# Weight matrices laid out on the host in contiguous 256-column blocks

**Trace summary.** How to read it: one execution, slowest core, us unless ns; L and a number is a source line. 1 busy time by engine, 2 the same in 40 slices (tenths; PEclk the granted TensorE clock), 3 DMA queues, 4 the chain that set the end, 5 groups by cost and what they waited for, 6 DMA issues and landing times.

```text
span 4976.7 us, 64175 instructions; the slowest of 8 cores (4907.0 to 4976.7 us)
## 1 busy us (share of the span) xinstructions
PE 3772.9 (76%) x25184; PEld 2216.8 (45%) x25184; DVE 1300.3 (26%) x2294; ACT 1345.3 (27%) x3046; POOL 345.6 (7%) x332
## 2 busy tenths in 40 slices
PE   0179766664858999889896399677785899999994
PEld 0035444452424444444442177334443555655651
DVE  0121355556221121212022300322232122122123
ACT  0221233334331121203022411433344122122133
POOL 1000000000001111111111000000000010000000
PEclk9889877786979999999998698555577899999996
DMA  9835544551437869786866224000023354565552
GB/s 159 91 38 68 63 58 56 65 63 21 53 43 94 96 85 103 86 102 76 100 85 75 31 38 52 1 1 1 1 27 42 47 73 62 74 77 66 67 63 80
DMA packets 578470, 308.88 MB, mean 62 GB/s; under 512 B 19936, under 2 KB 573888, under 8 KB 578176
## 3 DMA queue, kind: packets, MB, share of 16 engines
q0 software_dynamic: 563584, 283.78, 47.6%
q1 hardware_dynamic: 14592, 21.01, 1.5%
HBM read 579.03 MB, written 10.17 MB: 118 GB/s over the span
## 4 chain that ended last, share of the span: by engine, by line
PE 55%; DVE 13%; ACT 13%; DMA 11%; issue 6%; another core or an unknown queue 1%; DVEq 0%; ACTq 0%; POOL 0%; SPq 0%; POOLq 0%
PE ps L211 55%; ACT SCR L214 7%; DMA RING<-wgu 7%; ACT HBraw L214 6%; DMA RING<-wmod 3%; DVE X L407 3%; DVE HBraw L572 3%; DVE HBraw L834 2%; DVE SCR L387 2%; DVE HBraw L635 1%; DVE SCR L374 1%; DVE HBraw L632 1%; DMA yT<-SCR 0%; DVEq L85 0%
## 5 line engine op out<-in xcount | busy, mean ns | idle before, releaser
L211 PE MATMUL ps<-HBraw,RING 128*128 128x352 bf16 (+5 forms) x11136 | 1808.7, 327 | 347.4 <-ACT HBraw L214 279.8
L211 PEld LDWEIGHTS ps<-HBraw,RING 128*128 128x128 bf16 (+1 forms) x11136 | 1042.3, 99 | 1107.0 <-issue 396.7
L211 PE MATMUL ps<-UBraw,RING 128*128 128x352 bf16 (+2 forms) x5760 | 983.4, 325 | 115.4 <-ACT SCR L214 93.2
L211 PEld LDWEIGHTS ps<-UBraw,RING 128*128 128x128 bf16 x5760 | 517.6, 98 | 580.2 <-issue 251.0
L407 DVE TENSOR_TENSOR X<-X,SCR 128x352 f32<-128x352 f32 (+2 forms) x672 | 368.1, 548 | 739.0 <-ACT SCR L214 739.0
L211 PE MATMUL ps<-UBraw,HBraw 128*128 128x288 bf16 (+1 forms) x2480 | 338.2, 303 | 266.1 <-DVE HBraw L599 251.3
L214 ACT ACTIVATE SCR<-ps,MOD 128x16 f32<-128x16 f32 (+4 forms) x960 | 387.8, 446 | 523.4 <-DVE X L407 310.7
L214 ACT ACTIVATE SCR<-ps 128x352 f32<-128x352 f32 (+2 forms) x264 | 127.2, 482 | 1309.7 <-PE ps L211 1309.7
L464 DVE TENSOR_TENSOR UBraw<-ps,SCR 128x352 bf16<-128x352 f32 (+2 forms) x264 | 144.4, 547 | 1281.4 <-PE ps L211 1281.4
L211 PEld LDWEIGHTS ps<-UBraw,HBraw 128*128 128x128 bf16 x2480 | 234.1, 110 | 358.5 <-issue 269.7
L214 ACT ACTIVATE HBraw<-HBraw 64x256 f32<-64x256 f32 (+7 forms) x528 | 191.0, 389 | 392.0 <-DVE HBraw L834 363.2
(11 more groups left out here) (69 smaller groups left out, 1581.7 us busy)
## 6 DMA issues: line engine op xcount, KB each, us to landing
RING<-wmod POOLq DMA_DIRECT2D x96, 1024.0 KB, 14.6
RING<-wgu POOLq DMA_DIRECT2D x88, 1024.0 KB, 10.2
RING<-wdn POOLq DMA_DIRECT2D x80, 512.0 KB, 5.7
RING<-wpw POOLq DMA_DIRECT2D x24, 1024.0 KB, 10.6
RING<-wqkv POOLq DMA_DIRECT2D x10, 1024.0 KB, 9.9
X<-xT SPq DMA_DIRECT2D x4, 2368.0 KB, 23.6
yT<-SCR SPq DMA_DIRECT2D x16, 528.0 KB, 2.7
RING<-wo POOLq DMA_DIRECT2D x8, 1024.0 KB, 9.4
```

The source lines that it names most:

```text
L211: return PE.emit(nc.tensor.matmul(out, lhsT=lhsT, rhs=rhs, start=start, stop=stop, **kw))
```

**Old kernel.**

| what | us |
|---|---|
| median of 2 runs | 5288.51 |
| the two runs | 5185.80 and 5391.23 |
| the profiled execution, its own time | 4977.77 |
| its span (slowest core) | 4976.7 |
| TensorE matmuls busy | 3772.9 (76%) |
| ScalarE busy | 1345.3 (27%) |
| VectorE busy | 1300.3 (26%) |
| GpSimd busy | 345.6 (7%) |
| weight queue, share of the 16 DMA engines | 47.6% |

**Task.**

```python
def swiglu(h, w_gu, w_down):
    g, u = jnp.split(h @ w_gu, 2, axis=-1)
    return (jax.nn.silu(g) * u) @ w_down

# each layer i of 2
mod = jax.nn.silu(c) @ p['w_mod'][i] + p['b_mod'][i]
sh1, sc1, g1, sh2, sc2, g2 = jnp.split(mod, 6, axis=-1)
h = modulate(rms_norm(x, p['norm_mix'][i]), sh1, sc1)
# i = 0: y = conv_module(h, ...)      i = 1: y = windowed attention with w_qkv, w_o
x = x + g1[:, None, :] * y
h = modulate(rms_norm(x, p['norm_ffn'][i]), sh2, sc2)
x = x + g2[:, None, :] * swiglu(h, p['w_gu'][i], p['w_down'][i])
```

**Modification.** The host stores each weight matrix as a list of blocks, each block with its partition first, so that the 16 rows of 256 float32 values that go to one partition are 16 KB in one run (for the down projection, 8 rows and 8 KB, of which the last group of each layer uses 4 KB). Before, the 16 rows were a row of 256 values each, 1 KB, cut from a matrix 2048 to 12288 columns wide. The loads on the chip keep their number, their order, their bytes, their destination and their semaphores.

```diff
-    wmod = dt_in("wmod", (2, D, 6 * D))
-    wpw1 = dt_in("wpw1", (D, 2 * D))
...
-    wgu = dt_in("wgu", (2, D, 2 * DFF))
-    wdn = dt_in("wdn", (2, DFF, D))
+    wmod = dt_in("wmod", (96, 128, KC, 256))
+    wpw1 = dt_in("wpw1", (16, 128, KC, 256))
...
+    wgu = dt_in("wgu", (88, 128, KC, 256))
+    wdn = dt_in("wdn", (96, 128, GRP, 256))
...
-        def wblock(name, W, r0, nk, c0, ncols):
-            src = W[r0:r0 + nk * 128, c0:c0 + ncols].rearrange("(k p) c -> p k c", p=128)
-            plan.append((name, nk, ncols, src))
+        def wblock(name, Wt, blk, nk):
+            plan.append((name, nk, 256, Wt[blk, :, 0:nk, :]))
...
-            wblock(f"mod0_{b}", wmod[0], 0, KC, 256 * b, 256)
+            wblock(f"mod0_{b}", wmod, b, KC)
...
-                    wblock(f"gu{li}_{j}", wgu[li], 0, KC, 256 * j, 256)
+                    wblock(f"gu{li}_{j}", wgu, 44 * li + j, KC)
...
-                    wblock(f"dn{li}_{G}_{b}", wdn[li], j0 * 128, j1 - j0, 256 * b, 256)
+                    wblock(f"dn{li}_{G}_{b}", wdn, (li * 6 + G) * 8 + b, j1 - j0)
...
+    def tile_w(W, nl):
+        N = W.shape[1]
+        return np.ascontiguousarray(W.reshape(nl, KC, 128, N // 256, 256).transpose(0, 3, 2, 1, 4).reshape(nl * (N // 256), 128, KC, 256))
```

More of the change, by code:

```diff
@@ L106, in build_nc @@
     identf = dt_in("identf", (128, 128))
-    wmod = dt_in("wmod", (2, D, 6 * D))
-    wpw1 = dt_in("wpw1", (D, 2 * D))
-    wpw2 = dt_in("wpw2", (D, D))
-    wqkv = dt_in("wqkv", (D, 2560))
-    wo = dt_in("wo", (D, D))
-    wgu = dt_in("wgu", (2, D, 2 * DFF))
-    wdn = dt_in("wdn", (2, DFF, D))
+    wmod = dt_in("wmod", (96, 128, KC, 256))
+    wpw1 = dt_in("wpw1", (16, 128, KC, 256))
+    wpw2 = dt_in("wpw2", (8, 128, KC, 256))
+    wqkv = dt_in("wqkv", (10, 128, KC, 256))
+    wo = dt_in("wo", (8, 128, KC, 256))
+    wgu = dt_in("wgu", (88, 128, KC, 256))
+    wdn = dt_in("wdn", (96, 128, GRP, 256))
     yT = dt_out("yT", (D, NQ))
@@ L232, in build_nc @@
         plan = []
-        def wblock(name, W, r0, nk, c0, ncols):
-            src = W[r0:r0 + nk * 128, c0:c0 + ncols].rearrange("(k p) c -> p k c", p=128)
-            plan.append((name, nk, ncols, src))
+        def wblock(name, Wt, blk, nk):
+            plan.append((name, nk, 256, Wt[blk, :, 0:nk, :]))
         for b in range(16):
-            wblock(f"mod0_{b}", wmod[0], 0, KC, 256 * b, 256)
+            wblock(f"mod0_{b}", wmod, b, KC)
         for c in range(16):
-            wblock(f"pw1_{c}", wpw1, 0, KC, 256 * c, 256)
+            wblock(f"pw1_{c}", wpw1, c, KC)
         for b in range(16, 48):
-            wblock(f"mod0_{b}", wmod[0], 0, KC, 256 * b, 256)
+            wblock(f"mod0_{b}", wmod, b, KC)
         for b in range(8):
-            wblock(f"pw2_{b}", wpw2, 0, KC, 256 * b, 256)
+            wblock(f"pw2_{b}", wpw2, b, KC)
         for li in range(2):
             if li == 1:
-                wblock("kv_k", wqkv, 0, KC, 2048, 256)
-                wblock("kv_v", wqkv, 0, KC, 2304, 256)
+                wblock("kv_k", wqkv, 8, KC)
+                wblock("kv_v", wqkv, 9, KC)
                 for b in range(8):
-                    wblock(f"q_{b}", wqkv, 0, KC, 256 * b, 256)
+                    wblock(f"q_{b}", wqkv, b, KC)
                 for b in range(8):
-                    wblock(f"wo_{b}", wo, 0, KC, 256 * b, 256)
+                    wblock(f"wo_{b}", wo, b, KC)
             ngrp = (NFF + GRP - 1) // GRP
@@ L257, in build_nc @@
                 for j in range(j0, j1):
-                    wblock(f"gu{li}_{j}", wgu[li], 0, KC, 256 * j, 256)
+                    wblock(f"gu{li}_{j}", wgu, 44 * li + j, KC)
                     if li == 0:
-                        wblock(f"mod1_{j}", wmod[1], 0, KC, 256 * j, 256)
+                        wblock(f"mod1_{j}", wmod, 48 + j, KC)
                         if j == NFF - 1:
                             for b in range(NFF, 48):
-                                wblock(f"mod1_{b}", wmod[1], 0, KC, 256 * b, 256)
+                                wblock(f"mod1_{b}", wmod, 48 + b, KC)
                 for b in range(8):
-                    wblock(f"dn{li}_{G}_{b}", wdn[li], j0 * 128, j1 - j0, 256 * b, 256)
+                    wblock(f"dn{li}_{G}_{b}", wdn, (li * 6 + G) * 8 + b, j1 - j0)
         ring = {"next_pf": 0, "next_use": 0, "free": [None, None, None], "load": {}, "hold": None}
@@ L977, in _host_inputs @@
     ohrel[bk, np.arange(255)] = 1.0
+    def tile_w(W, nl):
+        N = W.shape[1]
+        return np.ascontiguousarray(W.reshape(nl, KC, 128, N // 256, 256).transpose(0, 3, 2, 1, 4).reshape(nl * (N // 256), 128, KC, 256))
+    w_dn = f(inp["w_down"])
+    wdn_t = np.zeros((2, 6, 8, 128, GRP, 256), np.float32)
+    for li in range(2):
+        for G in range(6):
+            j0, j1 = G * GRP, min(NFF, (G + 1) * GRP)
+            blk = w_dn[li, j0 * 128:j1 * 128, :].reshape(j1 - j0, 128, 8, 256)
+            wdn_t[li, G, :, :, 0:j1 - j0, :] = blk.transpose(2, 1, 0, 3)
+    wdn_t = wdn_t.reshape(96, 128, GRP, 256)
     shared = {
@@ L981, in _host_inputs @@
         "identf": np.eye(128, dtype=np.float32),
-        "wmod": f(inp["w_mod"]), "wpw1": wpw1, "wpw2": f(inp["w_pw2"])[0], "wqkv": f(inp["w_qkv"])[0], "wo": f(inp["w_o"])[0],
-        "wgu": wgu, "wdn": f(inp["w_down"]),
+        "wmod": tile_w(f(inp["w_mod"]).reshape(2 * D, 6 * D), 2),
+        "wpw1": tile_w(wpw1, 1), "wpw2": tile_w(f(inp["w_pw2"])[0], 1), "wqkv": tile_w(f(inp["w_qkv"])[0], 1),
+        "wo": tile_w(f(inp["w_o"])[0], 1), "wgu": tile_w(wgu.reshape(2 * D, 2 * DFF), 2), "wdn": wdn_t,
     }
```

**Estimate beforehand.** The weight queue was taken to bound the kernel only in parts; 90 us of modulation waits, 60 of gate/up waits and 20 of clock gave 170 of 4977 us, so 5100 from 5288.5 us; range 4810 to 5250 us, 8 in 10.

**After the run.** Faster: a run takes 2.7% less time than it did.

The changed kernel took 4841.8 us, the median of 11 runs (4838.8 to 5163.2). The kernel before, of which now 10 runs are known, has a median of 5132.5 us (4962.1 to 5391.2). The ratio of the two is 0.9727, with a 95% interval of 0.9707 to 0.9746: faster by 2.7%.

The account below looks back on a forecast made before the run.

Parts of the forecast that it names:

- The place: Startup and first FFN: the weight queue binds only in these parts; the second FFN and the attention stay unchanged.
- The mechanism named: Weight loads: a packet costs 67 ns; one run of up to 16 KB per partition saves a third of a block's DMA time.
- the fear that a packet goes by its bytes alone: Weight queue: packet cost goes by bytes read, so only some 60 us are gained; within 2%, chance 0.33.
- the packet theory: Weight loads: a packet costs 67 ns, so longer runs take a third less DMA time for a block.
- The gate/up waits: TensorE's 66.1 us of waits for gate/up weights would lose about 60 us.
- The modulation waits: TensorE's waits for modulation weights: the first, 59 us, hardly changes; the remaining 156 us lose about 90 us.
- The clock: First FFN: with the gaps gone the clock rises from 0.95 towards 1.00, about 20 us gained.
- The feared way to slower: Both whole FFNs: a denser TensorE is granted less clock, losing some 240 us, about 5400 us; slower by over 2%: 0.07.
- The sum: Whole kernel: savings together 170 us of 4977, or 3.4%.

**Why the prediction was wrong, and where it was right.**

**The main cause.** Almost all of the gain comes from one property of one matrix: the rows of the modulation matrix were 48 KB apart, and blocks cut from it at that pitch landed late in the first FFN, where a gate/up load stands right behind each of them. In the first FFN a modulation load took 16.2 us from issue to landing, and the gate/up load queued behind it 19.8 us. The ring gives a load the time of one pair of blocks, 16.84 us, so TensorE waited for 16 of the 44 gate/up loads, mostly for 4.5 us. The change cut these landings to 10.3 and 15.0 us, and the first FFN went from 1331 to 1214 us on the slowest cores (medians of all cores 1311.8 and 1210.9 us). With the kernel before and nothing but 1024 unused columns on that matrix (rows 52 KB apart) the landings were 11.1 and 15.3 us, the first FFN 1216.1 us and the time 4866 to 4868 us. With the modulation matrix alone laid out in blocks it was 4849 to 4857 us, and with the gate/up matrix alone 4958 to 4971 us and no clear gain in that stage (1314.4 us). The pitch alone is not enough: between the startup and the first FFN loads of the same matrix landed in 9.6 to 11.4 us before and were no faster with the padded pitch.

**The place was right.** The prediction read the startup and the first FFN as the only stages in which the weight queue binds, and put the second FFN and the attention down as unchanged. So it was: the second FFN is 1033.7 us before and 1033.3 us after.

**The mechanism named was wrong.** It said that a packet costs 67 ns, that longer runs save a third of a block's DMA time, and that the waits fall for that. The saving is real, and the fear that a packet goes by its bytes alone did not come true: the queue's share went from 47.6% to 35.5% of the span, 2369 us to 1718 us, 27% less. But it is not what the first FFN gained by. With dense blocks that kept 563,584 packets and a share of 47.1% that stage took 1214.0 us. The failing step is to read a queue's mean packet cost and share as the time of a load: a load is done when its last packet is. At the startup the mechanism holds in part: there dense blocks with small packets took 183.9 us and with large ones 169.0 us, yet large packets from runs far apart 183.8 us. The page of before held a weak hint that the prediction did not use: modulation loads landed in 14.6 us and gate/up loads in 10.2 us, with equal bytes, packets and engines. It is weak because these medians mix stages: modulation loads took 22.9 us in the startup, 10.5 us between it and the first FFN and 16.2 us in the first FFN, gate/up loads 19.8 us there and 9.6 us in the second. At first the packet theory was followed by a second wrong theory, a budget of summed packet time against the matmuls of a pair; laying out gate/up alone, which fitted that budget and brought no gain, refuted it.

**The gate/up waits: right in size.** 60 us forecast, 66.1 us gone. They were not the gate/up loads' own: these waits remained, 62.1 us, with the gate/up matrix alone in blocks, since its loads lie in the queue behind the late modulation loads.

**The modulation waits: too large.** 90 us were forecast. On the slowest cores the startup gained 23.6 us and the waits for modulation weights within the first FFN 20.4 us, 44 us together. At the startup a part of the gain turned into a new wait. The small inputs that `silu(c)` needs are queued behind 9.5 MB of activations, and the first matmul, which waited until 59 us for its weights, now waits until 65 us for `silu(c)`, while the full ring keeps the weight queue idle. With the small inputs loaded first the startup took 149 to 151 us, 19 us less, and the kernel 4823 to 4825 us. The rest of the forecast never was there, as the engines stay full from then on (share 1.00 behind 66 us).

**The clock: right, somewhat small.** 20 us were forecast, about 30 us came. Behind a wait of 4.5 us the granted clock was 0.50 for 4.5 us, and the 96 matmuls of that block took 18.45 us in place of 16.19 us. Over the first FFN it rose from 0.94 to 0.98. The feared way to slower, a denser TensorE that is granted less clock, did not show: over the span it went from 0.852 to 0.860.

**The sum and the time.** Forecast were 170 of 4977 us, 3.4%; measured were 138 us between the profiled executions, and 2.7% by the ratio. The sum is mis-sized by the modulation term: 90 us stood there, and 44 us came. The predicted time of 5100 us lies further off than that, 258 us above the 4841.8 us measured, mostly because of its base. It was scaled from a median of 5288.5 us over two runs, both well above the 4977 us of the profiled execution, and the changed kernel's runs lie mostly at 4839 to 4843 us. The profiled execution's own time, less the sum, gives 4808 us; by that base the error would have been 34 us.

**Two rules of the Trainium skill.** The Trainium skill, in "DMA: Bandwidth & Descriptors", under "Latency and other measured facts", warns of slow copies between HBM tensors where rows lie at large powers of two apart (its slow cases are 2 to 8 MiB, and 512 KiB is the fastest of its unpadded series), and says that a few KiB of padding or contiguous tiles restore the rate. The remedy agrees with this case: 4 KB of padding brought 96 us. The condition is wider here: 48 KB is no power of two and far below its cases, and the 6 MB between a partition's rows lie within their range but are no power of two either; runs laid 1.4 and 1.5 MB apart left the first FFN at 1211.4 us. Here the measurement decides. The Trainium skill's table "Specifications" on the same page gives 512 bytes as the least transfer for line rate. No run shows a step in the first FFN at 512, 1024 or 8192 bytes written (1214.0, 1212.6, 1210.9 us); at 256 bytes it took 1250.9 us, which agrees.

**What stays open.** A pitch of 48 KB also puts a partition's sixteen rows 128 x 48 KB = 6 MB apart. Which of the two distances makes loads late, and whether it lies in the HBM or in how packets fall on engines, was not tried. Nor is it shown why the loads between the startup and the first FFN are not late: they come more slowly, they have no gate/up load behind them, and they read the first layer's half of the matrix. The padding also makes the matrix 8% longer and so may move the tensors behind it in HBM; the layout in blocks cured the same loads without a change of size, so such a move is unlikely to be the cause, but no run pads at another place. Nor was any pitch but 44, 48 and 52 KB for wide matrices. The startup's gain of 15 us from dense blocks against long runs far apart was not followed up either.

**What to carry to other kernels.**

Compare the landing times of equal loads before costing a layout, stage by stage, since a median over the whole kernel mixes them. Where a matrix's loads land much later in one stage than in another (here 16.2 us against 10.5 us, but 10.3 against 10.6 us in the changed kernel), its pitch is a suspect, and a few KB of padding is the cheap test, long before all weights are laid out anew. Charge a wait to the load at the head of the queue, not to the one that TensorE waited for. A queue's share says how busy the engines are, not when a load is done.

**What was not expected of the hardware.**

- In the first FFN modulation loads of the same 2048 packets took 16.2 us at a row pitch of 48 KB and 11.1 us at 52 KB, with the same share of the engines (0.76) over the stage. Between the startup and the first FFN they took 10.5 and 13.5 us on the same two cores.
- Summed packet durations are no engine time: with 1,116,544 packets the share over the first FFN was 0.99, and loads still landed in 11.6 us (modulation) and 15.5 us (gate/up), hardly later than with 8 KB packets (10.3 and 15.0 us).
- Holding each load back by two waited memsets on GpSimd, 0.84 us, left the time at 4843 to 4845 us.
- Larger packets on the weight queue go with later landings on the other queue: the startup's last small load landed at 48.5 us before and at 63.4 us in the changed kernel. Over the 8 cores `silu(c)`, which waits for it, ran at 49.8 to 61.8 us before and at 63.8 to 67.2 us in the changed kernel.
